# Twelve dense weight blocks between the mLSTM's parts turned into seven block products

## The chip, the cores and the metric

One Trainium2 chip, one of its eight cores. The metric is the device time of one execution in microseconds; of several executions the median is taken.

## The reference, cut to what matters

One step of a hybrid decoder layer, D_MODEL 1024, on 544 tokens: a prompt of 512 and eight sample sequences of 4, float32.

```python
u = x * (1 + scale) + shift                       # adaLN from c
z, xbc, dt, q, k, v, ig, fg, og, up, gl = split(u @ w_in)
y_ssd  = rms_norm(ssd_scan(conv(xbc), dt, ...) * silu(z))      # Mamba-2, chunks of 128
h      = mlstm_scan(q, k, v, log i, log f, C0, n0, m0)         # 4 heads x 256, chunks of 128
y_m    = head_norm(h) * mlstm_norm_w * sigmoid(og)
y_pool = pool_mix(up, ...)
g      = sigmoid(gl + gate_b)                                  # three gates a channel
merged = g0 * (y_ssd @ w_br_ssd) + g1 * (y_m @ w_br_mlstm) + g2 * (y_pool @ w_br_pool)
x = layer_norm(ALPHA * x + (1 + gate) * (merged @ w_out))      # then a mixture of 16 experts
```

The mLSTM is a recurrence over chunks for the prompt, and over the given states C0 (8 sequences x 4 heads x 256 x 256) for the samples. The change concerns three products of u: `og` (qkvo blocks 12 to 15), the gates g0 (`gate0`) and g1 (`gate1`).

## The kernel before, in words

Activations lie transposed (features on partitions, 544 tokens along the row). Weights come as blocks of 1024 x 256 (1 MB) through a ring of four buffers (`weight_block`): a block is loaded when the block four places ahead of it in ORDER has been used. A block gives two output tiles (mi = 0, 1) of 128 features x 544 tokens; a row of tokens is done in two halves of 272.

A block is multiplied in one of two ways. **Dense** (`dense_part`): for each tile 8 steps of the sum over features (kt) times 2 halves, 32 matmuls of 272 columns, into PSUM banks 0 and 1 (tile 0) or 2 and 3 (tile 1); the evicting engine frees them by `acc_free`. **Seven products** (`fast_block`): the block and the activations are cut in 2 x 2 corners and multiplied by seven quarter products of 4 matmuls, 28 in all. It needs sums of weight corners (XT1, XT2, XT4 and one in place: four adds on GpSimd, `sum_weights`), sums of activation corners (the forms F5, F6, F7, F3: four VectorE instructions, `make_forms`, made once for many blocks), and sums of the products: ScalarE keeps product 1 (`fast_keep`) and evicts the first output quarter (`fast_c11`), VectorE makes five sums (`fast_second`, `fast_third`, `fast_last`). Before, z, xbc, qkvo 0 to 11 and br1 are done by seven products; up, gate2, br2, gate0, br0, qkvo 12 to 15 and gate1 are dense.

**Order of the work.** Each engine has one instruction stream, in the order in which the program text writes it; semaphores join them. On TensorE: adaLN blocks; gates of the recurrences; z and xbc; the SSD scan with dense blocks as fill; twelve qkvo blocks (QKV); then the mLSTM. Its prompt part has eight steps s (4 chunks c x 2 pairs of heads g): `ml_front` (transposes of k and v), `ml_scores`, `ml_mid` (numerators), `ml_states` twice, `ml_back` (transposes of the result). Between them stands fill: STEP_FILL units in four gaps, a unit being two matmuls of a dense block. Even steps have a gate0 block as fill, odd steps a br0 block. The sample part has four heads (`sample_head`), each with 29 units of qkvo 12 to 15 and gate1 as fill (HEAD_FILL: 6 behind the scores, 14 among the 16 state products, 7 ahead of the transposes, 2 behind them). The last 9 units come behind the heads. Then four br1 blocks, each with ada blocks ahead of it, out blocks, router, experts.

In a step VectorE makes, in this order: keys (`ml_keys`), exponents (`ml_exponents`), weights (`ml_weights`, L2055, behind ScalarE's exponential), two state updates (`ml_update`, L2090), the denominators and moments (`head_outputs`, to L2072, which sets `ml_h`), two more updates, `head_norm` (L2077, L2080, sets `ml_hn`), and `ml_finish` (L2100, sets `ml_out`). TensorE waits for `ml_hn` ahead of `ml_back` (L1064). In a sample head VectorE makes `sample_inputs` (to L2144), 16 state updates (L2153), `head_outputs`, `head_norm`, two products with the gate (L2163, L2165) and the result (L2169).

Behind the heads VectorE makes the forms for br1 (L1694 to L1697). GpSimd loads the rows of norms (L646 to L648, `rows1_loaded`) behind the sums of br1 0; VectorE's `row_pieces` (L2182) waits for them, and TensorE's `ada_spread` (L795, L796) for `row_pieces`. The merges of gate1 are L2200 and L2201.

## Time and profile before

| | us |
|---|---|
| median of 3 runs (lowest, highest) | 1363.52 (1362.84, 1366.95) |
| the profiled execution: its time, its span | 1365.61, 1363.4 |
| TensorE busy in it (matmul) | 1280.0 (94%) |
| TensorE busy with weight loads | 930.1 (68%) |
| VectorE, ScalarE, GpSimd busy | 610.6 (45%), 245.2 (18%), 284.9 (21%) |
| chain of waits: TensorE, VectorE, DMA | 78%, 10%, 9% of the span |
| dense line L721: matmul instructions | 1792 |
| seven-product line L741: matmul instructions | 1456 |

Engines are named PE (TensorE), PEld (its weight loads), DVE (VectorE), ACT (ScalarE), POOL (GpSimd), SP (the queue of weights). A float32 matmul shows as two instructions. An arrow in square brackets is idle time of the engine just ahead of an instruction and what ended it. Spans are us from the start of the span; the time of an execution is 2.2 us above its span here.

### The profile page before, as it was taken

To read this page: it belongs to the slowest core of one execution; us is meant where nothing else is said; L and a number is where in the kernel's file an instruction comes from. 1 tells how busy PE (TensorE), PEld (TensorE's weight loads), DVE (VectorE), ACT (ScalarE), POOL (GpSimd) and SP (SyncE) were. 2 spreads that over 40 slices of the span, in tenths; PEclk is the share of its full clock that TensorE was granted. 3 is DMA by queue.
4 is the path that set the end of the run, shared out by engine and by line. 5 is a ranking of instruction groups with operands and counts; after the bars stand their busy time and mean duration, and the time that the engine had idled before them with its cause. 6 is when DMAs were issued, how large, how long until landed. Compare 5 with 4: busy or idle time off the path is not lost.

```text
span 1363.4 us, 15094 instructions
## 1 busy us (share of the span) xinstructions
PE 1280.0 (94%) x5956; PEld 930.1 (68%) x5956; DVE 610.6 (45%) x1095; ACT 245.2 (18%) x379; POOL 284.9 (21%) x302
## 2 busy tenths in 40 slices
PE   5899999999999999999999999997999999999964
PEld 2577878777777888888888767675768744444421
DVE  0786654665357132235545434453364473111117
ACT  1121221121111100012223122210001111111114
POOL 0434326860002243310000001133110010000020
PEclk9999999999999999999999999999999989999987
DMA  9621322122523221222122345529471544999843
GB/s 386 250 93 64 125 68 96 52 90 80 201 93 130 87 88 68 100 95 85 52 77 74 129 151 186 180 99 337 176 315 72 205 155 168 352 363 339 323 151 132
DMA packets 46611, 214.23 MB, mean 157 GB/s; under 512 B 5456, under 2 KB 19120, under 8 KB 32328
## 3 DMA queue, kind: packets, MB, share of 16 engines
q1 hardware_dynamic: 32720, 158.18, 32.0%
q0 software_dynamic: 13824, 55.13, 11.7%
q8 instruction: 46, 0.75, 0.2%
q14 instruction: 21, 0.17, 0.0%
HBM read 181.60 MB, written 32.05 MB: 157 GB/s over the span
## 4 chain that ended last, share of the span: by engine, by line
PE 78%; DVE 10%; DMA 9%; ACT 1%; POOL 1%; issue 1%; SPq 0%; DVEq 0%; ACTq 0%; POOLq 0%
PE PS L721 27%; PE PS L741 21%; PE PS L1270 6%; PE PS L1171 4%; PE PS L1288 3%; DMA proj<-in_wexp 3%; DMA ring<-in_wstream 3%; DMA G<-in_rowv 1%; PE PS L1192 1%; PE PS L1116 1%; PE PS L901 1%; PE PS L870 1%; PE PS L784 1%; PE PS L1056 1%; DMA ring<-in_wexp 1%
## 5 line engine op out<-in xcount | busy, mean ns | idle before, releaser
L721 PE MATMUL PS<-uT,ring 128*128 128x272 f32 x1280 | 308.1, 395 | 0.0
L721 PEld LDWEIGHTS PS<-uT,ring 128*128 128x128 f32 x1280 | 239.1, 190 | 59.7 <-issue 13.9
L721 PE MATMUL PS<-proj,ring 128*128 128x272 f32 x512 | 121.5, 393 | 1.6 <-ACT proj L1459 1.6
L721 PEld LDWEIGHTS PS<-proj,ring 128*128 128x128 f32 x512 | 96.3, 190 | 22.9 <-ACT proj L1459 2.1
L741 PE MATMUL PS<-uT,ring 128*128 128x272 f32 x352 | 90.0, 399 | 6.3 <-DVE proj L1697 3.9
L524 POOL TENSOR_TENSOR work<-ring 128x512 f32<-128x512 f32 x26 | 33.9, 1305 | 234.2 <-PE PS L741 173.1
L741 PEld LDWEIGHTS PS<-uT,ring 128*128 128x128 f32 x352 | 67.3, 192 | 21.7 <-issue 6.1
L741 PE MATMUL PS<-proj,ring 128*128 128x272 f32 x288 | 73.7, 402 | 1.7 <-DVE proj L1713 1.2
L524 POOL TENSOR_TENSOR work<-work,ring 128x512 f32<-128x512 f32 x52 | 73.9, 1421 | 2.0
L1270 PE MATMUL PS<-proj,work 128*128 128x512 f32 x160 | 70.7, 595 | 3.3 <-DMA proj<-in_wexp 3.3
L741 PEld LDWEIGHTS PS<-proj,ring 128*128 128x128 f32 x288 | 55.2, 194 | 16.3 <-issue 3.6
L741 PE MATMUL PS<-proj,work 128*128 128x272 f32 x256 | 63.3, 393 | 0.0
L1171 PE MATMUL PS<-ring,merged 128*128 128x256 f32 x256 | 57.3, 381 | 0.0
L741 PEld LDWEIGHTS PS<-proj,work 128*128 128x128 f32 x256 | 49.0, 191 | 10.3
L2345 DVE TENSOR_TENSOR work<-work,PS 128x256 f32<-128x256 f32 x16 | 6.7, 421 | 109.9 <-ACT work L1623 109.9
L1270 PEld LDWEIGHTS PS<-proj,work 128*128 128x128 f32 x160 | 29.6, 190 | 37.8 <-issue 36.2
L1171 PEld LDWEIGHTS PS<-ring,merged 128*128 128x128 f32 x256 | 47.9, 190 | 7.5 <-issue 1.2
L741 PE MATMUL PS<-work,ring 128*128 128x272 f32 x192 | 47.9, 392 | 0.0
L741 PE MATMUL PS<-work 128*128 128x272 f32 x192 | 47.9, 392 | 0.0
L673 POOL DMA_INDIRECT work<-u_rows,ridx x16 | 15.3, 956 | 152.8 <-PE PS L1261 124.6
L1270 PE MATMUL PS<-ring,work 128*128 128x512 f32 x96 | 43.8, 610 | 1.6 <-DMA ring<-in_wexp 1.6
L741 PE MATMUL PS<-uT,work 128*128 128x272 f32 x176 | 43.9, 392 | 0.0
(491 smaller groups left out, 1766.3 us busy)
## 6 DMA issues: line engine op xcount, KB each, us to landing
ring<-in_wstream SPq DMA_DIRECT2D x79, 1024.0 KB, 4.9
proj<-in_wexp SPq DMA_DIRECT2D x10, 3072.0 KB, 13.4
ring<-in_wexp SPq DMA_DIRECT2D x6, 3072.0 KB, 12.4
expert_rows<-proj SPq DMA_DIRECT2D x16, 512.0 KB, 13.2
proj<-in_caug POOLq DMA_DIRECT2D x10, 514.0 KB, 6.3
out_cm_s<-proj POOLq DMA_DIRECT2D x10, 514.0 KB, 4.5
...
```

The source lines that it names most:

```text
L524: g_.tensor_tensor(dst, x, y, ALU.add).then_inc(weight_sums, 1)
L673: pool.indirect_dma_start(X3[b % NBUF], None, u2rows, bass.IndirectOffsetOnAxis(ap=ridx[:, b:b + 1], axis=0)).then_inc(x_got[b % NBUF], 16)
L721: last = mm(acc(mi)[:, h, :], wblk(b % RING, kt, mi), rhs[:, kt, h * HALF:(h + 1) * HALF], start=kt == 0, stop=kt == KT - 1)
L741: last = mm(PS[:, bank, 0:HALF], w[:, q, :], x[:, q, :], start=first and q == 0, stop=q == 3, skip_group_check=True)
L784: last = mm(PS[32 * j:32 * j + 32, 4 + n % 2, 0:256], cTs[:, kt, :], (ahead(b) if b < RING else ring[:, b % RING, :])[:, kt * 256:(kt + 1) ...
L870: last = mm(PS[:, 4, (h - 8 * g) * 64:(h - 8 * g + 1) * 64], Es[:, h * P:(h + 1) * P], xdt[:, h * 64:(h + 1) * 64], start=True, stop=True)
L901: last = mm(acc(n % 2)[:, h, :], ring[:, b0 % RING, (g * 2 + k) * 256 + m * P:(g * 2 + k) * 256 + m * P + P], upt[:, 2 * g + k, h * HALF:( ...
L1056: mm(PS[:, 6 + k, 0:257], kw[:, h * 256 + k * P:h * 256 + (k + 1) * P], vaug[:, h, :], start=True, stop=True).then_inc(ml_st, 1)
L1116: mm(PS[:, 5 + m % 3, 0:257], km[32 * r:32 * r + 32, jh, k * P:(k + 1) * P], vs[32 * r:32 * r + 32, :], start=True, stop=True, tile_positi ...
L1171: last = mm(PS[:, 2 * (c % 2) + i // 2, i % 2 * 256:i % 2 * 256 + 256], merged[:, kt, t0:t0 + P], ring[:, b % RING, kt * 256:(kt + 1) * 25 ...
L1270: last = mm(PS[:, 2, :], XT3[b % NBUF][:, kt, :], E3[b % NBUF][:, kt * 512:(kt + 1) * 512], start=kt == 0, stop=kt == KT - 1)
L1288: last = mm(PS[:, 4 + n, :], HT3[b % NBUF][:, f * P:(f + 1) * P], E3[b % NBUF][:, 4096 + f * 1024 + n * 512:4096 + f * 1024 + (n + 1) * 51 ...
```

## The change

Twelve blocks (gate0, qkvo 12 to 15, gate1) become seven-product blocks. A unit is still two matmuls, so a block has 14 units in place of 16: gate0 steps have fill of 2, 6, 4, 2 units, a head 27 units (5 ahead of its transposes), and 1 unit stands behind the heads. `fast_block` is split into units (`fast_part`), and each product waits only for what it reads. VectorE's five sums for these blocks are written into its stream among the mLSTM's work, ScalarE's evictions likewise (sigmoids then run in place over the finished tiles); GpSimd's sums of weights go into the loop that moves the C states, for br1 0 too.

The forms of u for these blocks lie in G (`scan_forms`): two are copied in QKV, one is made at its end, and F7 stays where it overwrites a quarter of uT, after the last dense use of uT. Kept product and partial sums lie in the output tile itself (`parts_of`), so C11 is evicted after part 3 is made. Late weight sums share a tile with the router's tables. br1's loads of rows stand ahead of the remaining sums and wait for gate1's last product; br1 0's last sums stand ahead of the wait for the rows. z 0's sums are written earlier among the row operations.

```diff
-FILL = ([x for i in range(4) for x in (("gate0", i), ("br0", i))] + [("qkvo", 12 + i) for i in range(4)]
-        + [("gate1", i) for i in range(4)])
-STEP_FILL = (2, 6, 4, 4)
-AFTER_SCAN, HEAD_FILL = 3, (6, 14, 7, 2)
+STEP_BLOCKS = [x for i in range(4) for x in (("gate0", i), ("br0", i))]
+HEAD_BLOCKS = [("qkvo", 12 + i) for i in range(4)] + [("gate1", i) for i in range(4)]
+FILL = STEP_BLOCKS + HEAD_BLOCKS
+STEP_FILL = ((2, 6, 4, 2), (2, 6, 4, 4))
+FAST_UNITS = 14
+AFTER_SCAN, HEAD_FILL = 3, (6, 14, 5, 2)
...
+SCAN_BLOCKS = [("gate0", i) for i in range(4)] + HEAD_BLOCKS
+FAST_BLOCKS = IN_BLOCKS + QKV_BLOCKS + SCAN_BLOCKS + BR1_BLOCKS
...
+        f7 = uT[:, 0:4, HALF:NT]
...
+        def parts_of(name, i):
+            return out_quarter(name, i, 0, 0), out_quarter(name, i, 0, 1), out_quarter(name, i, 1, 0)
...  GpSimd
+            sum_weights("gate0", 0)
             pool.wait_ge(group_done, product(*QKV_BLOCKS[-1], 7))
             for i in range(NCB):
                 if i == 2:
+                    for k in range(1, 4):
+                        sum_weights("gate0", k)
+                    sum_weights(*HEAD_BLOCKS[0])
                     pool.wait_ge(ml_rep, 1)
...
             for i in range(16):
+                if i % 4 == 0:
+                    sum_weights(*HEAD_BLOCKS[i // 2 + 1])
                 pool.wait_ge(ml_updone, i + 1)
...
+                if i % 4 == 3:
+                    sum_weights(*(HEAD_BLOCKS + BR1_BLOCKS)[i // 2 + 1])
...
             pool.wait_ge(ml_out, NS + 4)
-            sum_weights("br1", 0)
+            pool.wait_ge(group_done, product("gate1", 3, 7))
             for i in range(3):
                 pool.dma_start(rows_p[i], rowv[:, i, :]).then_inc(rows1_loaded, 16)
...  TensorE
+            def fast_part(name, i, x, first, last_):
+                made = {"z": 0, "xbc": 0, "br1": 11}.get(name, 8 if (name, i) in SCAN_BLOCKS else 4)
+                for u in range(first, last_):
+                    k, half = u // 2, u % 2
+                    if half == 0:
+                        if k == 0:
+                            wait_block(b)
+                            if n:
+                                pe.wait_ge(c11_out, n)
+                            if behind_dense:
+                                pe.wait_ge(acc_free[0], ACCS[name, i] // 2 + 1)
+                        elif k == 1:
+                            pe.wait_ge(weight_sums, WSUMS * n + 2)
+                            pe.wait_ge(forms_ready, made + 2)
+                            if n:
+                                pe.wait_ge(sums_out, SUMS * (n - 1) + 2)
+                        elif k == 2:
+                            pe.wait_ge(p1_kept, n + 1)
+                        elif k == 3:
+                            pe.wait_ge(weight_sums, WSUMS * n + 3)
+                            pe.wait_ge(forms_ready, 8 if made == 4 else made + 3)
+                            pe.wait_ge(sums_out, SUMS * n + 1)
...                       # k 4: sums of the block before, acc_free[1]; k 5: fourth weight sum
+                        else:
+                            pe.wait_ge(forms_ready, 11 if made == 8 else made + 4)
+                            pe.wait_ge(sums_out, SUMS * n + 3)
...
-            fast_emptied(FAST[QKV_BLOCKS[-1]] + 1)
...  ScalarE
             def fast_c11(name, i):
                 act.wait_ge(group_done, product(name, i, 3))
+                act.wait_ge(sums_out, SUMS * FAST[name, i] + 2)
...
+            def scan_sigmoids(name, i):
+                n = FAST[name, i]
+                act.wait_ge(c11_out, n + 1)
+                act.wait_ge(sums_out, SUMS * (n + 1))
+                for m in range(2):
+                    t = out_tile(name, i, m)
+                    nc.scalar.activation(t, t, ACT.Sigmoid, ...)
...
             for s, (c, g) in enumerate(STEPS):
+                if name == "gate0":
+                    act.wait_ge(gate_used, 8 + 2 * i - 1 if i else 8)
+                    fast_keep(name, i)
                 act.wait_ge(ml_d, s + 1)
                 do(nc.scalar.activation(e, e, ACT.Exp), ml_exp)
+                if name == "gate0":
+                    fast_c11(name, i)
                 act.wait_ge(ml_h, s + 1)
                 do(nc.scalar.activation(sd, sd, ACT.Sqrt, ...), ml_sd)
+                if name == "gate0":
+                    scan_sigmoids(name, i)
...
+                for j, (name, i) in enumerate(HEAD_BLOCKS):
+                    for at, evict in ((2, fast_keep), (8, fast_c11), (FAST_UNITS, scan_sigmoids)):
+                        if emptied[0] < FAST_UNITS * j + at <= u:
+                            evict(name, i)
...  VectorE, start
             make_forms(uT, in_forms)
+            fast_second("z", 0)
...
             do(v.tensor_scalar(G[0:68, 4, :], G[0:68, 3, :], 0.0, None, ALU.is_equal))
-            fast_second("z", 0)
+            fast_third("z", 0)
...  VectorE, ahead of QKV and in it
+            dve.wait_ge(group_done, done("gate2", 3, 1))
+            do(v.tensor_tensor(F7, corner(uT, 0, 1), corner(uT, 0, 0), ALU.subtract), forms_ready)
             merge_half(2, 6)
...
+                if n in (5, 6):
+                    do(v.tensor_copy(scan_forms[n - 5], qkv_forms[n - 5]), forms_ready)
+                if n == 11:
+                    do(v.tensor_tensor(scan_forms[3], corner(uT, 1, 0), scan_forms[1], ALU.subtract), forms_ready)
...  VectorE, the steps (each sum under: if name == "gate0")
                 ml_weights(s)
+                    fast_second(name, i)
+                    fast_part3(name, i)
                 ml_update(s, 0)
                 head_outputs(s, P, 2 * g, 2, 4, c, hs)
+                    fast_c22(name, i)
                 ml_update(s, 1)
+                    fast_c21(name, i)
                 head_norm(s, P, 2 * g, 2, hs)
+                    fast_c12(name, i)
                 ml_finish(s)
...  VectorE, the heads
+            def sums_until(u):
+                for j, (name, i) in enumerate(HEAD_BLOCKS):
+                    for at, add_up in ((4, fast_second), (8, fast_part3), (10, fast_c22), (12, fast_c21), (FAST_UNITS, fast_c12)):
+                        if summed[0] < FAST_UNITS * j + at <= u:
+                            add_up(name, i)
...
                         m = 4 * q + r
+                        if m % 3 == 0:
+                            sums_until(head_start(h) + HEAD_FILL[0] + min(m, HEAD_FILL[1]))
...
+                sums_until(head_start(h))
                 sample_inputs(h)
...
                 head_norm(n, L, h, 1, hs)
+                sums_until(head_start(h) + sum(HEAD_FILL[:3]))
...
+                fast_last("br1", i)
                 if i == 0:
                     dve.wait_ge(rows1_loaded, 16 * 7)
-                row_pieces(N_ADA_FIRST + 3 * i)
-                fast_last("br1", i)
+                    row_pieces(N_ADA_FIRST)
```

## Rows read from the trace of the kernel before

**Rows 1.** Busy time by stage: stretch, length, then each engine's busy us (instructions), clock, DMA

```profile
598.00:768.00 170.00, 169.53 (x828) 143.68 (x828) 88.60 (x232) 46.88 (x56) 0.85 (x2) 1.00 0.24 76
768.00:905.00 137.00, 136.64 (x746) 95.90 (x747) 56.95 (x148) 32.58 (x43) 16.35 (x31) 1.00 0.51 167
```

**Rows 2.** Chain of waits, QKV stage: start us, length us, what ran

```profile
469.11 128.35 PE PS L741 x560
```

**Rows 3.** Timeline of the second gate0 step: start us, length us, engine, line, operation

```profile
653.45 0.17 DVE L2072 COPY xs<-xs 128x2 f32<-128x2 f32 x1
...
654.06 1.00 DVE L2090 SCALAR_TENSOR_TENSOR work<-work,wpb,PS 128x257 f32<-128x257 f32 x2 [0.45 <-PE PS L1056]
...
655.41 0.86 DVE L2080 TENSOR_SCALAR xs<-xs 128x256 f32<-128x256 f32 x2
...
657.89 0.60 PE L1064 MATMUL PS<-C,xs 128*128 128x128 f32 x4
```

**Rows 4.** Timeline, VectorE beside GpSimd's adds (66 to 84, 942) and without (967)

```profile
66.48 1.67 DVE L1746 TENSOR_TENSOR G<-G 68x544 f32<-68x544 f32 x1
67.53 1.75 POOL L524 TENSOR_TENSOR ring<-ring 128x512 f32<-128x512 f32 x1
...
68.19 0.44 DVE L1718 TENSOR_TENSOR proj<-PS,work 128x272 f32<-128x272 f32 x1
...
79.11 1.04 DVE L1767 TENSOR_TENSOR mp<-G 4x1 f32<-4x1 f32 x1
...
83.73 0.15 DVE L1767 TENSOR_TENSOR mp<-G 4x1 f32<-4x1 f32 x1
...
942.93 1.71 DVE L2201 TENSOR_TENSOR merged<-merged,proj 128x544 f32<-128x544 f32 x1
...
967.38 0.72 DVE L2201 TENSOR_TENSOR merged<-merged,proj 128x544 f32<-128x544 f32 x1
```

**Rows 5.** Timeline of sample head 0, and a sigmoid of head 2

```profile
769.19 5.77 PE L721 MATMUL PS<-uT,ring 128*128 128x272 f32 x24
...
772.67 0.18 DVE L2144 TENSOR_TENSOR work<-work,PS 32x32 f32<-32x32 f32 x1
...
795.50 6.68 PE L721 MATMUL PS<-uT,ring 128*128 128x272 f32 x28
...
798.67 0.40 DVE L2080 TENSOR_SCALAR xs<-xs 32x256 f32<-32x256 f32 x1
...
844.03 1.28 ACT L1542 ACT_TABLE_LOAD   x1 [0.65 <-PE PS L721]
845.32 0.62 ACT L1542 ACTIVATE proj<-PS 128x544 f32<-128x544 f32 x1
```

**Rows 6.** Timeline behind the heads, from the forms to br1 1

```profile
912.02 2.24 DVE L1695 TENSOR_TENSOR proj<-proj 128x1088 f32<-128x1088 f32 x1
...
920.34 0.71 ACT L1548 ACTIVATE proj<-PS,V 128x544 f32<-128x544 f32 x1 [6.62 <-PE PS L721]
...
923.05 0.55 POOL L648 DMA_DIRECT2D G<-in_rowv  x1
...
940.32 0.42 DVE L2182 SCALAR_TENSOR_TENSOR work<-PS,work 128x256 f32<-128x256 f32 x1 [7.06 <-DMA G<-in_rowv]
...
951.21 3.83 PE L741 MATMUL PS<-proj,ring 128*128 128x272 f32 x8
```

**Rows 7.** Timeline of the start: z 0's first product, and VectorE around it

```profile
53.36 3.72 PE L741 MATMUL PS<-uT,ring 128*128 128x272 f32 x8 [3.94 <-DVE proj L1697]
...
58.21 0.44 DVE L1737 TENSOR_SCALAR G<-G 68x544 f32<-68x544 f32 x1 [3.29 <-ACT G L1376]
...
72.88 0.44 DVE L1705 TENSOR_TENSOR work<-PS,work 128x272 f32<-128x272 f32 x1
```

**Rows 8.** Timeline, first instructions of QKV and of the mLSTM's steps

```profile
442.28 2.07 PE L741 MATMUL PS<-uT,ring 128*128 128x272 f32 x8 [1.14 <-DVEq L1875]
...
598.13 0.63 PE L1017 MATMUL PS<-C,proj 128*128 128x128 f32 x4 [0.69 <-DVE proj L1723]
```

207 lines of the change are left out of this document (107 added, 100 removed).

## The prediction

> **What bounds the kernel now.** I read the page first, then busy times by stage, then the chain of waits, then timelines around each place that the diff touches. The page (its busy line stands in the table ahead): TensorE is busy for 1280 of 1363.4 us, so a saving must take work from TensorE or close one of its few gaps. By stage [rows 1]: in the mLSTM's eight steps (598 to 768) TensorE is idle for 0.5 of 170 us, in the four sample heads (768 to 905) for 0.4 of 137. VectorE and ScalarE follow it there; the twelve dense blocks are what TensorE does between the mLSTM's parts. The chain prices them: 560 matmul instructions of 272 columns without a pause, 128.35 us, so 0.2292 each [rows 2]; those 560 are seven-product blocks, so such blocks can run without loss. One fp32 matmul is two instructions. The kernel deals work out in units of two matmuls: 4 x 0.2292 = 0.917 us. A dense block has 16 units, a seven-product block 14.
>
> **The change, part by part** (minus is time gained)
>
> **A. Fewer units.** 12 blocks x 2 units x 0.917 = -22.0 us: 8 units in the steps, 16 in the heads and behind them. TensorE ends last in both stages, so this is gain until VectorE, ScalarE or GpSimd is late. Rows 2 hold the same products with the same sums behind them. What they don't show is sums that stand in VectorE's queue among the mLSTM's own work; B and C follow that queue.
>
> **B. The four gate0 steps.** I take the second, whose c is 1 (the third and fourth repeat it). Its fill in front of `ml_back` shrinks from 4 units to 2. Now VectorE ends the heads' normalisation (L2080) at 656.27 and TensorE starts `ml_back` (L1064) at about 657.9 [rows 3], a slack of 1.6. Two sums of 0.44 (L1718 at [rows 4]; about 0.47 with the step to the next) come ahead of L2080: C22 behind L2072 (ends 653.62), which just fits before L2090, and C21 behind L2090 (ends 655.06). L2080 so ends near 656.7, while TensorE is free at 657.9 - 1.8 = 656.1 to 656.2: a wait of 0.5. For the first step, with a shorter chain, 0.35. Sum +1.9. The last sum (C12) and `ml_finish` then take 2 us and stand under 4 transposes, `ml_front` and 2 units. Ends: 0 if sums fit gaps, +7.3 if all of the 8 units is waited for.
> The added waits: `fast_keep` stands ahead of the exponential on ScalarE, but its product is ready before the exponents are; C11 waits for part 3 with only the square root behind it; the sigmoids wait for all five sums with `values` and the next exponential behind them, needed some 5.5 us later (6 units).
>
> **C. The four sample heads.** VectorE's sums stand between `sample_inputs` and the state updates, and behind `head_norm`. Where a block's second or fifth sum falls due early, TensorE waits. Unit numbers decide; a head is now 27 units and a block 14, so the place shifts.
> Head 0: its block needs the second product's sum after 3 units, 769.2 + 2.8 = 772.0; VectorE gets there when L2144 is done at 772.85, then 0.47: +1.4. [rows 5] Behind the updates the next block needs C22 after 3 of the 5 units: 795.5 + 2.8 = 798.3; `head_norm` (L2080) ends at 799.07, then 0.47: +1.2. [rows 5]
> Head 1: the same wait falls due a unit later, +0.4. Head 2: ScalarE keeps product 1 only behind the exponential, +0.2. Head 3: two sigmoids with a table load come ahead of that exponential, 1.28 + 2 x 0.62 = 2.5 [rows 5] against some 1.4 of slack: +1.1.
> GpSimd's adds of `head` blocks overlap two-input VectorE work in two heads: the size is unknown, between 0 and 1 per meeting ([rows 4]: L2201 takes 1.71 under an add, 0.72 without); I take +0.7. Sum +5.0, ends 0 and +10. Queued behind GpSimd's new sums are the stores and loads of C states; a state loaded there is read one head (34 us) later, which covers a delay of 5 to 8 us.
>
> **D. Behind the heads.** 8 of A's units stood here and covered `make_forms` and GpSimd's sums for br1 0. The sums move into head 3. The four forms (up to 2.24 us each [rows 6], the first less) now run beside the two ada blocks, and each product waits only for its own: F5 and F6 are ready some 5 us after gate1's end, and the second product comes at about 6.8; hidden, with 1.8 to spare. New ahead of br1 0: ScalarE makes two sigmoids after the last sum, then the ada copy: now 0.71 [rows 6], then 1.28 + 2 x 0.71 + 0.5 after the last product, so br1 0 starts 2 us later against gate1's end. That costs nothing while the rows of norms are later still: now their last load is issued at 923.05, lands before 940.32, and br1 1 starts at 951.21 [rows 6]. GpSimd's seven loads now wait for gate1's last product. GpSimd is free about 2 us after it (the four sums of br1 0, up to 1.75 each [rows 4], start with the fifth product's end), so they aren't issued earlier against that point. What shrinks is the 10.9 us from landing to br1 1: two sums of 0.47 go ahead of the wait, some merges lose GpSimd's add beside them (1.7 to 0.72 each, two of four), about 2 + 0.9. Taken: -3.0. Ends: 0 (the loads land 3 us later) and -6 (GpSimd free at once). This is beyond the 8 units in A.
>
> **E. The start.** z 0's first product no longer waits for the four forms, so TensorE starts as the gate matmuls end (about 49.4, 4 us earlier) instead of 53.36; the wait of 3.94 goes [rows 7]. VectorE's queue is the chain there. Its idle 3.29 us ahead of L1737 [rows 7] waits for ScalarE, which waits in its queue for z 0's first product; that comes before VectorE asks. VectorE then reaches z 1's first sum at about 68.7 instead of 72.88 [rows 7]: idle -2.5, adds of GpSimd no longer over L1746 (1.67 [rows 4], 0.72 for the 544 columns of L2201) -1.5 to -2.2, and one new wait for product 5 of 0.5. That is at most -4.2, at least 0, if the chain closes on another wait. Taken: -3.0.
>
> **F. Two waits that go.** QKV's first block waited 1.14 for the second dense accumulator, which it now needs four products later; the scan's first transposes waited 0.69 for the last block's sum, which they don't read [rows 8]. -1.8. F7 overwrites a quarter of uT and waits for gate2's last half; two merges are queued behind it, but the squares' sums ahead of it keep VectorE past that half, so it costs nothing; without that cover it would cost one form, 2.2 us. The two copies and one form added to VectorE in QKV (0.7, 0.7, up to 2.2) lie in a stage where it is a quarter busy; the last delays the first step's keys, with 0.3 us to spare in front of its fourth product.
>
> Results as their own part buffers, and weight sums in another tile, change addresses and no count. **Sum:** -22.0 + 1.9 + 5.0 - 3.0 - 3.0 - 1.8 = -22.9 us. The profiled execution took 1365.6 us (span 1363.4 and 2.2 around it), 2.1 above the median of the three runs (1363.5). From its own time: 1342.7; from the median, which is what the changed kernel will be held to: **1340.6**.
>
> **Rules against it.** ScalarE's row shows a table load of 1.28 us and the activation right behind it [rows 5]. The Trainium skill (ScalarE: Activation LUTs, What ACT_TABLE_LOAD costs) counts a drain as well, 2.66 us for every switch; by that head 3 would wait 1.4 longer and the sum be -21.5. The trace shows no such drain. The Trainium skill (SBUF — State Buffer, Who interferes with whom) says that a VectorE instruction with two SBUF inputs and a GpSimd instruction that reads SBUF block each other for the whole instruction. The rows agree, as to the excess and as to L1718, which reads PSUM and keeps 0.44 under an add [rows 4]; rival 3 is that rule at its worst.
>
> **Rivals.**
> 1. *VectorE's queue takes over the steps and heads.* For it: B's slack is only 1.6 us per step and C's waits rest on tenths. Against it: VectorE is busy for 89 and 57 us of 170 and 137 [rows 1], so it catches up at once. B at +7.3 and C at +10 leave -12.5: 1351.0.
> 2. *The gaps outside the scan don't close:* D and E give 0, as VectorE's chain at the start ends on another wait and the rows land later. For it: the row loads go out no earlier against gate1's end. Then -16.9: 1346.6.
> 3. *Slower: GpSimd's 48 adds hold up the chain.* They move beside the mLSTM. A tiny two-input VectorE instruction (L1767, 4x1) takes 1.04 us under an add and 0.15 without [rows 4]; L2062, L2063 and the exponents in every step are of that kind. If each add delays the path by 0.9, 48 x 0.9 = +43: 1384. It decides against the change from 26 delayed adds on. Against it: adds start after product 5, behind L2062 and L2063 of that step, and the sums read PSUM.
> 4. *It doesn't do what it says:* the 24 units are saved but a step's block and its neighbour wait for each other's banks (C11 now needs part 3, the next block needs C11), as much as they save: about 1362, no change. Against it: part 3 comes three products (5.5 us) ahead of the next block.
>
> **How the numbers follow.** Forecast (1335 to 1347) 0.62; rival 1 0.16; rival 2 0.12; rival 3 0.04; rival 4 0.06. 0.3% is 4.1 us, about what can be told from no change. Faster 0.91, same 0.05, slower 0.04. Range 1331 to 1352: below, D and E at their ends (-6, -4.2) with C at half of its price; above, rival 1.
>
> **What would show it.** Right: instructions of the dense line fall from 1792 to 1024 while the seven-product line gains 672; the steps and heads shrink by 16 units (14.7 us) less some 7 us of waits, the rest goes behind them; TensorE idle 0.3 to 0.6 us ahead of `ml_back` in gate0 steps alone; two waits near 1.3 us in head 0, on a sum of VectorE's; about 3 us less from the rows' landing to br1 1; z 1's first sum near 69. Wrong: idle time ahead of `ml_mid` or of a fourth product in the steps (rival 1), L2072 or `head_norm` over 1 us long under GpSimd's adds (rival 3), or matmuls of the new blocks further apart than 0.23 us.

## The result, and the profile of the changed kernel

The changed kernel takes 1353.77 us (median of four runs, 1351.06 to 1354.39) against 1365.2 for the kernel before: a ratio of 0.9914, with an interval of 0.989 to 0.9937. It is faster, by 11.4 us (0.9%), half of the 22.9 forecast, and 1.8 us above the upper end of the range.

The matmuls went as counted: the dense line (L742 here) has 1024 instructions where it had 1792. What the forecast has wrong is found by cutting both profiled executions at the same places of TensorE's stream and comparing the pieces. Every length below is a difference of two start times of TensorE; the first row counts from the span's start, the last to its end.

| stretch | before, us | changed, us | difference | forecast |
|---|---|---|---|---|
| span's start to z 0's first product | 53.36 | 50.39 | -2.97 | E, -3.0 in this row and the next |
| to xbc 0's fourth product | 34.90 | 37.33 | +2.43 | (in the row above) |
| to the scan's first transposes | 509.87 | 506.68 | -3.19 | F, -1.8 |
| eight steps, to head 0 | 170.23 | 169.94 | -0.29 | -7.3 + 1.9 = -5.4 |
| four heads, to gate1's end | 151.87 | 148.75 | -3.12 | -14.7 + 5.0 = -9.7 |
| to br1 1's first product | 30.98 | 25.02 | -5.96 | D, -3.0 |
| to the end of the span | 412.19 | 413.69 | +1.50 | 0 |
| sum | 1363.4 | 1351.8 | -11.6 | -22.9 |

So the steps and the heads with the units behind them, which lose 24 units (22.0 us) of work, became only 3.4 us shorter. Before, TensorE had next to no idle time there [rows 1]. Now it has. Busy time by stage, first of the kernel before, then of the changed one (stretch, length, busy us of PE, PEld, DVE, ACT and POOL, clock, DMA share, GB/s; the steps, then the heads to gate1's end):

```profile
598.13:768.36 170.23, 169.53 (x828) 143.65 (x828) 88.79 (x233) 46.88 (x56) 0.72 (x2) 1.00 0.24 76
768.36:920.23 151.87, 151.87 (x812) 107.98 (x813) 67.75 (x158) 35.59 (x47) 25.22 (x36) 1.00 0.49 160
```

```profile
594.40:764.34 169.94, 163.88 (x797) 136.88 (x795) 103.87 (x256) 44.27 (x60) 22.77 (x20) 1.00 0.25 76
764.34:913.09 148.75, 140.26 (x749) 96.19 (x749) 82.28 (x193) 38.79 (x61) 56.86 (x62) 0.99 0.48 164
```

TensorE's busy time fell by 5.7 and 11.6 and its idle time grew by 5.4 and 8.5; VectorE is busy for 15 us more in each stage, GpSimd for 22 and 32. The waits of TensorE in steps and heads (line, whose end it waited for, us in all, times, longest) say on whom:

```profile
PE PS L796 <- DVE proj L1763: 5.2, 3, 2.6
PE PS L796 <- DVE gs L1763: 2.9, 4, 0.7
PE PS L1108 <- DVE xs L2143: 2.5, 4, 0.6
PE PS L796 <- ACT proj L1395: 1.5, 2, 0.9
PE PS L796 <- DVE proj L1751: 1.3, 1, 1.3
```

L796 is a product of `fast_part`, L1763 the sum C22, L1751 the second sum, L2143 `head_norm`, L1395 ScalarE's kept product, L1108 `ml_back`. C22 alone accounts for 8.1 us: the seventh product adds into the bank that C22 reads, so it cannot start until C22 is done. These waits are longer than the list says, because TensorE's last matmul before a wait is drawn out to its modelled end. By starts, a wait of 0.73 costs 0.89, as the next section shows.

Two theories can explain late sums. *Theory 1, the adds:* GpSimd's sums of weights, which now run beside the mLSTM, hold VectorE's instructions up. *Theory 2, the order:* the sums stand at the wrong places of VectorE's queue, whatever GpSimd does.

### The profile page after: what moved, and what is told of

The parts are those of the page before. It is cut to its first block, busy times and chain, and to the rows that moved or that the text cites. A ratio compares the mean times of both kernels' runs of the same rounds, so it can differ in the third digit from the quotient of the medians.

```text
span 1351.8 us, 15196 instructions
## 1 busy us (share of the span) xinstructions
PE 1256.9 (93%) x5860; PEld 910.3 (67%) x5860; DVE 638.5 (47%) x1158; ACT 247.0 (18%) x399; POOL 342.5 (25%) x350
## 3 DMA queue, kind: packets, MB, share of 16 engines
q0 software_dynamic: 13824, 55.13, 11.4%
## 4 chain that ended last, share of the span: by engine, by line
PE 75%; DVE 12%; DMA 9%; ACT 2%; issue 2%; POOL 1%; SPq 0%; DVEq 0%; ACTq 0%; POOLq 0%
PE PS L796 30%; PE PS L742 17%; PE PS L1314 6%; PE PS L1215 4%; DMA proj<-in_wexp 3%; PE PS L1332 3%; DMA ring<-in_wstream 3%; PE PS L1160 1%; DMA G<-in_rowv 1%; PE PS L900 1%; DMA ring<-in_wexp 1%; PE PS L931 1%; PE PS L814 1%; PE PS L1090 1%; PE PS L849 1%
## 5 line engine op out<-in xcount | busy, mean ns | idle before, releaser
L796 PE MATMUL PS<-uT,ring 128*128 128x272 f32 x736 | 186.0, 399 | 6.5 <-ACT proj L1395 4.0
L796 PEld LDWEIGHTS PS<-uT,ring 128*128 128x128 f32 x736 | 139.1, 192 | 40.6 <-issue 6.0
L742 PE MATMUL PS<-proj,ring 128*128 128x272 f32 x512 | 121.5, 393 | 1.6 <-ACT proj L1504 1.6
L742 PE MATMUL PS<-uT,ring 128*128 128x272 f32 x512 | 120.7, 393 | 0.0
L742 PEld LDWEIGHTS PS<-uT,ring 128*128 128x128 f32 x512 | 96.4, 190 | 23.9 <-issue 5.2
L742 PEld LDWEIGHTS PS<-proj,ring 128*128 128x128 f32 x512 | 96.3, 190 | 22.9 <-ACT proj L1504 2.1
L534 POOL TENSOR_TENSOR shared<-ring 128x512 f32<-128x512 f32 x16 | 20.4, 1275 | 235.7 <-PE PS L796 189.0
L796 PE MATMUL PS<-proj,ring 128*128 128x272 f32 x288 | 71.9, 395 | 1.8 <-DVE proj L1763 1.3
L534 POOL TENSOR_TENSOR work<-ring 128x512 f32<-128x512 f32 x22 | 28.5, 1293 | 172.4 <-PE PS L796 172.3
L796 PEld LDWEIGHTS PS<-proj,ring 128*128 128x128 f32 x288 | 54.1, 190 | 15.4 <-issue 4.3
L534 POOL TENSOR_TENSOR work<-work,ring 128x512 f32<-128x512 f32 x44 | 60.0, 1363 | 1.7
L1314 PEld LDWEIGHTS PS<-proj,work 128*128 128x128 f32 x160 | 29.9, 192 | 39.3 <-issue 36.5
L534 POOL TENSOR_TENSOR ring<-ring 128x512 f32<-128x512 f32 x38 | 50.3, 1324 | 0.0
L796 PE MATMUL PS<-G,shared 128*128 128x272 f32 x192 | 49.7, 397 | 0.0
L796 PE MATMUL PS<-work 128*128 128x272 f32 x192 | 47.9, 392 | 0.0
L796 PE MATMUL PS<-uT,work 128*128 128x272 f32 x176 | 43.9, 392 | 0.0
```

Of the source, the lines that this page charges most:

```text
L534: g_.tensor_tensor(dst, x, y, ALU.add).then_inc(weight_sums, 1)
L742: last = mm(acc(mi)[:, h, :], wblk(b % RING, kt, mi), rhs[:, kt, h * HALF:(h + 1) * HALF], start=kt == 0, stop=kt == KT - 1)
L796: last = mm(PS[:, bank, 0:HALF], w[:, q, :], t[:, q, :], start=new and q == 0, stop=q == 3, skip_group_check=True)
L1314: last = mm(PS[:, 2, :], XT3[b % NBUF][:, kt, :], E3[b % NBUF][:, kt * 512:(kt + 1) * 512], start=kt == 0, stop=kt == KT - 1)
```

## The steps: late sums, and what GpSimd holds up

The second gate0 step of the changed kernel, VectorE, GpSimd and TensorE in order of time (start, length, operation):

```profile
649.28 1.27 POOL L534 TENSOR_TENSOR shared<-shared,ring 128x512 f32<-128x512 f32 x1
649.43 1.03 PE L1100 MATMUL PS<-work 128*128 128x257 f32 x4
649.52 1.05 DVE L2135 COPY xs<-xs 128x2 f32<-128x2 f32 x1
650.61 0.44 DVE L1763 TENSOR_TENSOR gs<-PS,gs 128x272 f32<-128x272 f32 x1
651.19 2.07 PE L796 MATMUL PS<-G,ring 128*128 128x272 f32 x8 [0.73 <-DVE gs L1763]
652.91 0.86 DVE L2143 TENSOR_SCALAR xs<-xs 128x256 f32<-128x256 f32 x2
653.91 0.63 PE L1108 MATMUL PS<-C,xs 128*128 128x128 f32 x4 [0.65 <-DVE xs L2143]
```

L2135 is L2072 of [rows 3], a copy of two elements per partition. It took 0.17 us and now takes 1.05: it ends when the add that runs beside it ends (649.28 + 1.27 = 650.55). C22, queued behind it, ends at 651.05. Without those 0.88 us it would have ended at 650.17. TensorE asks for it at 649.43 + 0.87 (four matmuls of 257 columns, start to start) = 650.30 and starts at 651.19: 0.89 lost. `ml_back` then loses 0.89 more (651.19 + 1.83 = 653.02, start at 653.91), together nearly the two units saved.

Copies that an add holds stood in the trace of the kernel before as well, at a place where the forecast did not look. L1814, a copy of 35 elements per partition, takes 0.18 us alone and 0.98 to 1.01 beside an add, and ends with it:

```profile
100.01 0.18 DVE L1814 COPY merged<-merged 128x35 f32<-128x35 f32 x1
123.27 1.27 POOL L524 TENSOR_TENSOR work<-work,ring 128x512 f32<-128x512 f32 x1
123.58 1.00 DVE L1814 COPY merged<-merged 128x35 f32<-128x35 f32 x1
```

**GpSimd's adds later.** The weight sums for a gate0 block wait until the gate0 step before it is over, so that they run in the br0 step.

```diff
                     for k in range(1, 4):
+                        pool.wait_ge(ml_out, 2 * k - 1)
                         sum_weights("gate0", k)
+                    pool.wait_ge(ml_out, 7)
                     sum_weights(*HEAD_BLOCKS[0])
```

> GpSimd's weight sums for gate0 1, 2, 3 and for the heads' first block wait until the gate0 step before them is finished, so that its adds run in the br0 steps. Theory 1 (the adds hold up VectorE): the copy ahead of C22 (L2135) falls from 1.04-1.16 to 0.17 us in the four gate0 steps, C22 is done 0.9 earlier, the wait ahead of the seventh product (0.71 to 0.73 us in each) goes, and TensorE's transposes of the result come 0.9 earlier: 4 x 0.9 = -3.5 us, about 1350.3. Theory 2 (the order of VectorE's queue alone): C22 is late whatever GpSimd does, the waits stay: 1353.8. If the br0 steps have no room for the adds, they get longer by up to 0.9 each and the gain is given back.

Measured: 1350.34 us, ratio to before 0.9887 (0.9836 to 0.9937). The interval is wide, since the experts' part differs by some us from run to run, so the length of the stage decides. From transposes to transposes a gate0 step takes 20.28, 20.29 and 20.28 us where the changed kernel has 21.16, 21.16 and 21.19; a br0 step stays at 21.33. The second gate0 step of this kernel:

```profile
649.31 0.17 DVE L2137 COPY xs<-xs 128x2 f32<-128x2 f32 x1
```

```profile
650.10 2.07 PE L798 MATMUL PS<-G,ring 128*128 128x272 f32 x8
652.82 0.63 PE L1110 MATMUL PS<-C,xs 128*128 128x128 f32 x4 [0.65 <-DVE xs L2145]
```

(The line numbers of `fast_part` and behind are two higher here.) The copy is back at 0.17, the seventh product waits no more, and the step is 0.88 shorter: theory 1, at its forecast size. The wait ahead of `ml_back` (0.65) is still there: that part is not GpSimd's.

**C21 behind `head_norm` as well.**

```diff
-                if name == "gate0":
-                    fast_c21(name, i)
-                else:
+                if name != "gate0":
                     merge_half(0, 2 * i)
                 head_norm(s, P, 2 * g, 2, hs)
                 if name == "gate0":
-                    fast_c12(name, i)
+                    fast_last(name, i)
```

> The steps alone: GpSimd's adds wait for the end of the gate0 step as in the run with the late sums, and VectorE's C21 comes behind head_norm. With the adds away a gate0 step is 20.28 us from transposes to transposes, where 21.22 of before less two units (1.83) would be 19.39. Theory 2 (order of VectorE's queue) puts the 0.9 that is left on C21 (0.47) ahead of head_norm, with TensorE's wait of 0.65 ahead of the transposes of the result: 19.4 to 19.8 per step, so the three steps and the first gain 3 x 1.4 to 1.8 against the changed kernel, some -6 us in all. Theory 1 (the adds alone) has nothing left to gain: 20.3.

Measured: 1347.65 us, ratio 0.987 (0.984 to 0.9901). A gate0 step takes 19.80 us; the eight steps together 164.43 us in place of 169.94. `ml_back` waits 0.17:

```profile
648.58 0.86 DVE L2145 TENSOR_SCALAR xs<-xs 128x256 f32<-128x256 f32 x2
649.47 0.44 DVE L1774 TENSOR_TENSOR gs<-PS,gs 128x272 f32<-128x272 f32 x1
649.58 0.63 PE L1110 MATMUL PS<-C,xs 128*128 128x128 f32 x4 [0.17 <-DVE xs L2145]
```

L1774 (C21) is now behind L2145 (`head_norm`). So both theories hold in the steps. A gate0 step of before less two units would be 21.22 - 1.83 = 19.39 us, and the changed kernel's is 1.77 longer: 0.88 of it is the adds, 0.48 the place of C21, and 0.41 is left.

**The held copy left out.** If the adds hold up just that copy, it is enough to remove it: ScalarE's square root can read the variances where the statistics left them.

```diff
-                do(v.tensor_copy(hs[0:L, 9 * nh:10 * nh], mv[:, :, 1]), ml_h)
...  ScalarE
-                do(nc.scalar.activation(sd, sd, ACT.Sqrt, ...), ml_sd)
+                do(nc.scalar.activation(sd, var, ACT.Sqrt, ...), ml_sd)
```

> VectorE's copy of the variances (L2135), which GpSimd's adds hold up by 0.9 us in each gate0 step, is left out: ScalarE's square root reads the variances where the statistics left them. GpSimd's adds stay where they are. Theory 1 in its narrow form (the adds hold that one instruction, and the statistics, the reciprocals and the sums that read PSUM run beside them at their own length): a gate0 step falls from 21.15 to 20.1-20.3 us as it did with the adds moved away, a br0 step and a head by 0.0 to 0.2: -4 us, 1349.8. Rival (whatever stands under the add is held): the next instruction takes the 0.9 us and the step stays at 21.0 or more: 1353.

Measured: 1350.37 us, ratio 0.9894 (0.9867 to 0.9922), but a gate0 step takes 21.00 us. The narrow form of theory 1 falls in the steps. C22 is now early, and the add catches a later instruction:

```profile
652.81 1.27 POOL L534 TENSOR_TENSOR shared<-shared,ring 128x512 f32<-128x512 f32 x1
652.83 0.17 DVE L2139 RECIPROCAL xs<-xs 128x2 f32<-128x2 f32 x1
653.03 1.65 DVE L2142 TENSOR_SCALAR xs<-xs 128x256 f32<-128x256 f32 x2
```

The reciprocal runs at its own length beside the add, and `head_norm` (0.86 above) takes 1.65. The wait moved from the seventh product to `ml_back` (5.8 us in four waits). The 4.1 us that this kernel gained in the heads (144.63) came with two things seen there: its wait in head 0 was 2.24 and no stretch of matmuls at TensorE's lower clock followed (the next section shows one), and an add in head 1 started behind the first product with the gate. The second came with the copy in place too. In the run with the later adds, which keeps the copy, the same product in head 1 starts in the same 0.01 us as the add, keeps its 0.69 and stretches the add to 1.83, and TensorE's wait behind it is 0.92, where it is 2.02 in the changed kernel. There the add starts 0.01 us ahead of the product, and the product takes 1.80. So part of this gain hangs on which of the two starts first; what the missing copy, 0.14 us long in the heads, adds to it was not tested.

## The heads: both at once, and the clock

The end of head 0 in the changed kernel (C22 of qkvo 13, L1763, stands behind `head_norm`, L2143, and the product with the gate, L2249):

```profile
794.00 2.00 PE L796 MATMUL PS<-uT,shared 128*128 128x272 f32 x8
795.59 1.12 DVE L2249 TENSOR_TENSOR proj<-proj 128x512 f32<-128x512 f32 x1
796.23 1.60 POOL L534 TENSOR_TENSOR shared<-shared,ring 128x512 f32<-128x512 f32 x1
796.93 1.04 DVE L2143 TENSOR_SCALAR xs<-xs 32x256 f32<-32x256 f32 x1
798.01 0.44 DVE L1763 TENSOR_TENSOR proj<-PS,proj 128x272 f32<-128x272 f32 x1
798.59 2.91 PE L796 MATMUL PS<-G,ring 128*128 128x272 f32 x8 [2.59 <-DVE proj L1763]
801.78 2.73 PE L796 MATMUL PS<-uT,ring 128*128 128x272 f32 x8
```

L2249 took 0.69 and L2143 0.40 before [rows 5 has the second]; beside the adds the two take 1.07 longer in all. And eight matmuls that take 2.00 us elsewhere take 2.91 and 2.73: the granted clock fell behind the wait to 0.50, the lower of its two levels, 1.2 GHz (stretch, length, then the engines; the clock is the third number from the end):

```profile
800.00:802.00 2.00, 2.00 (x7) 1.11 (x6) 0.39 (x1) 0.00 (x0) 0.33 (x1) 0.50 0.00 0
```

**All new adds but the first block's made small**: 4 columns in place of 512, which leaves out most of the sums of weights; waits and counts stay.

```diff
-                add(XT1, quarter(b, 0, 0), quarter(b, 0, 1))
+                add(cut(XT1), cut(quarter(b, 0, 0)), cut(quarter(b, 0, 1)))
...                       # cut = t[:, :, 0:1] for all of SCAN_BLOCKS but the first; the other three adds likewise
```

> GpSimd's sums of weights for the twelve new blocks but the first are made of 4 columns in place of 512, so part of the computation is left out; the waits and counts stay. It shows what GpSimd's adds cost in all. Theory 1 (the adds hold up VectorE): L2135 falls to 0.17 us in the steps, head_norm from 1.04 to 0.40 and the product with the gate from 1.12 to 0.69 in head 0; the steps gain 3.5 us, the heads 2 to 4: about 1347. Theory 2 (order of VectorE's queue alone): under 1 us is gained, 1353. What still waits after it is the order's share.

Measured: 1345.31 us, ratio 0.9856 (0.981 to 0.9902); a gate0 step 20.27 (20.28 with the adds moved, so moving them took away all that they cost), heads 143.45 in place of 148.75. In this order of the queues the adds cost 3.6 us in the steps and 5.3 in the heads. In head 0 the instructions have their old lengths, and the wait is 1.52, near the 1.2 that the forecast made of the order alone; no half clock follows it:

```profile
790.74 0.69 DVE L2250 TENSOR_TENSOR proj<-proj 128x512 f32<-128x512 f32 x1
791.65 0.40 DVE L2144 TENSOR_SCALAR xs<-xs 32x256 f32<-32x256 f32 x1
792.67 2.07 PE L797 MATMUL PS<-G,ring 128*128 128x272 f32 x8 [1.52 <-DVE proj L1764]
```

**C22 ahead of `head_norm`, and the product with the gate behind it**, adds as they are:

```diff
                 head_outputs(n, L, h, 1, 4, c, hs)
+                sums_until(head_start(h) + sum(HEAD_FILL[:2]) + 2)
+                head_norm(n, L, h, 1, hs)
                 dve.wait_ge(og_ready, 2 * h + 2)
                 do(v.tensor_tensor(proj[:, 2 * h, 0:TP], ...))
-                head_norm(n, L, h, 1, hs)
```

> In the heads C22 comes ahead of head_norm and of the first product with the gate, and that product behind head_norm. Theory 2 (the order of VectorE's queue): the waits ahead of a seventh product at the end of heads 0 and 1 (2.59 and 2.02 us) fall below 0.5, and with the first of them goes the stretch at half clock behind it (800 to 803): -4 to -6 us, about 1349. Theory 1 (the adds alone): head_norm keeps its 1.04 us under an add (0.40 without), TensorE waits for it instead at the transposes of the result, and no more than 2 us are gained: 1352.

Measured: 1350.49 us, ratio 0.9893 (0.9848 to 0.9938); heads 144.89. Theory 2's waits went as forecast (2.59 to 0.18, 2.02 to none, no half clock), theory 1's did not come. But 3.9 us were gained and not 4 to 6 in full, since a new wait took a part: the next head's first transposes wait for the head's result (L2257; by the program text, since the profile names no releaser and shows "issue"), which stands behind a product with the gate that takes 1.64 beside the adds, 0.69 without.

```profile
794.44 1.64 DVE L2251 TENSOR_TENSOR proj<-proj 128x512 f32<-128x512 f32 x1
798.44 0.41 PE L1137 MATMUL PS<-C,work 128*128 128x128 f32 x2 [1.15 <-issue]
```

**The whole order of the heads.** The two products with the gate, which nothing needs before br1, move into the next head's state updates; the second sums of the blocks that begin with heads 0 and 1 into `sample_inputs`; ScalarE keeps a block's first product ahead of the sigmoids of the block before.

```diff
+                if h:
+                    gate_products(h - 1)
                 sample_states(h)
                 head_outputs(n, L, h, 1, 4, c, hs)
+                sums_until(head_start(h) + sum(HEAD_FILL[:2]) + 2)
+                head_norm(n, L, h, 1, hs)
...
+                if h == 3:
+                    gate_products(h)
                 sums_until(head_start(h) + sum(HEAD_FILL[:3]))
...                       # the second sums in sample_inputs; ScalarE: keeps first, then sigmoids
```

> The heads alone, GpSimd's adds as they are: C22 ahead of head_norm, the two products with the gate of a head moved into the next head's state updates (the last head's behind head_norm), the second sums of the blocks that begin with heads 0 and 1 inside sample_inputs, and ScalarE keeps a block's first product ahead of the sigmoids of the block before. From the first transposes of head 0 to the end of gate1 the changed kernel takes 148.75 us, before less 16 units would be 137.2. Theory 2 (order of the queues): 138 to 140, -9 to -11 us, about 1343.5. Theory 1 (the adds hold up VectorE wherever its work stands): the heads keep the 5.3 us that the small adds saved, so 143 to 145, -4 to -6: 1348.5.

Measured: 1342.03 us, ratio 0.9847 (0.9803 to 0.9891); heads 140.07, with GpSimd's adds untouched (`head_norm` of head 0 still takes 1.38 under one, and TensorE's wait there is 0.18). Theory 2 for the heads: with the right order the adds cost next to nothing, since what they hold up is no longer what TensorE waits for next. The waits that are left, 0.88 and 1.04 us in heads 2 and 3, are for ScalarE's kept product.

## The start

Here E failed. TensorE did start 3 us earlier, and lost 2.4 of them before xbc 0:

```profile
59.83 0.44 DVE L1763 TENSOR_TENSOR proj<-PS,proj 128x272 f32<-128x272 f32 x1 [1.39 <-PE PS L796]
60.30 1.42 DVE L1796 TENSOR_TENSOR G<-G 68x544 f32<-68x544 f32 x1
69.54 3.61 PE L796 MATMUL PS<-uT,ring 128*128 128x272 f32 x8 [2.49 <-ACT proj L1395]
70.58 0.44 DVE L1751 TENSOR_TENSOR proj<-PS,proj 128x272 f32<-128x272 f32 x1
```

z 1's third product (69.54) waits for ScalarE's kept product, and runs at half clock behind that wait. VectorE's chain has two new delays: it waits for z 0's fifth product (1.39) and meets GpSimd's add at L1796.

The half clock does not come every time. Nine profiled executions have this start unedited, and each has a wait of 2.49 to 2.52 us there. In five of them, this one among them, the clock fell, and the stretch took 37.33 to 37.56 us; in the other four it did not, and the stretch took 35.83 or 35.84. One of the four, the run with C22 ahead of `head_norm`:

```profile
68.94 2.10 PE L796 MATMUL PS<-uT,ring 128*128 128x272 f32 x8 [2.50 <-ACT proj L1395]
```

So an edit of the start has to be compared with both: 35.83 at full clock, about 37.5 at half.

**ScalarE keeps z 1's first product ahead of z 0's last evictions.**

```diff
-            z_rest(0)
             fast_keep("z", 1)
+            z_rest(0)
```

> At the start ScalarE keeps z 1's first product ahead of z 0's last two sigmoid-weighted quarters, which stood ahead of it. Theory A (ScalarE's queue ends the wait of z 1's third product): its wait of 2.49 us goes and with it the product at half clock (3.61 in place of 2.0); VectorE's two waits for z 1's products (0.22 and 1.39 us) go, and xbc 0's fourth product comes 1.6 us earlier than 87.72: 1352.2. Theory B (VectorE's chain of row operations is what ends last here): TensorE waits at the next sum instead, and xbc 0's fourth product stays at 87.7: 1353.8.

Measured: 1354.88 us in all, ratio 0.992 (0.9891 to 0.9948). z 0's first product to xbc 0's fourth took 35.64 us in place of 37.33. That is the 1.6 us of theory A in number, but not by its mechanism: the third product's wait is gone, and the next product waits for VectorE's second sum instead, which is the mechanism of theory B.

```profile
71.65 2.07 PE L796 MATMUL PS<-proj,ring 128*128 128x272 f32 x8 [2.32 <-DVE proj L1751]
```

What is missing from 37.33 is the half clock, which did not come in this execution. Against the four executions without it the edit gains 0.2 us (35.83 to 35.64). A later kernel with the same edit (all edits together, below) has the same wait, the clock fell behind it, and the stretch took 37.28:

```profile
69.95 2.98 PE L798 MATMUL PS<-proj,ring 128*128 128x272 f32 x8 [2.30 <-DVE proj L1756]
```

So VectorE's chain is what ends last here, and the 1.69 us of the one execution were luck.

**z 0's part 3 and C22 back behind the reciprocal**, with the edit above:

```diff
-            fast_third("z", 0)
             do(v.tensor_tensor(G[0:68, 3, :], G[0:68, 3, :], G[0:68, 4, :], ALU.add))
             do(v.reciprocal(G[0:68, 3, :], G[0:68, 3, :]))
+            fast_third("z", 0)
```

> The start: ScalarE keeps z 1's first product early, as in the run with that edit alone, and z 0's part 3 and C22 go back behind the reciprocal of the row operations, where they stood before. Theory (the early C22 cost VectorE's chain 1.6 us of waiting for z 0's fifth product and put the row operations under GpSimd's adds): the reciprocal ends near 62.2 in place of 65.3, z 0's last product waits some 1.8 us for C22, and z 1's second sum still comes 0.7 us earlier than with the first edit alone, so xbc 0's fourth product starts 35.0 us behind z 0's first (37.33 in the changed kernel, 35.64 with the first edit): 1351.4. Rival (the reordering was right, and only ScalarE's queue was in the way): 35.6 or more.

Measured: 1355.65 us in all, ratio 0.9922 (0.9893 to 0.9951); the stretch took 35.02 us, where 35.0 was expected. That is 0.6 less than with the first edit alone, both at full clock. TensorE now waits 1.70 for C22, and the wait of 2.3 us in z 1 is gone:

```profile
62.90 2.07 PE L796 MATMUL PS<-proj,ring 128*128 128x272 f32 x8 [1.70 <-DVE proj L1763]
```

So with both, E would have been -2.97 + 0.12 = -2.85, near its forecast. The total shows nothing of it: this execution's rows of norms landed 21.1 us behind gate1's end and br1 1 began at 30.2.

## Behind the heads

The changed kernel behind br1 0: last load of rows issued, first use, first merge, `ada_spread`, br1 1 (compare [rows 6]):

```profile
917.77 0.55 POOL L666 DMA_DIRECT2D G<-in_rowv  x1
932.00 0.42 DVE L2271 SCALAR_TENSOR_TENSOR work<-PS,work 128x256 f32<-128x256 f32 x1 [0.40 <-DMA G<-in_rowv]
932.91 0.72 DVE L2291 TENSOR_TENSOR proj<-proj,work 128x544 f32<-128x544 f32 x1
936.96 0.67 PE L825 MATMUL PS<-G,C 128*128 128x256 f32 x2 [0.82 <-DVE gs L2271]
938.11 2.10 PE L796 MATMUL PS<-proj,ring 128*128 128x272 f32 x8
```

The loads go out later against gate1's end, as forecast (4.68 us behind it, 2.82 before), and land a little earlier (18.9, not 20.1). From landing to br1 1 it is 6.1 us, where it was 10.9: all four merges are at 0.72, ahead of br1 1's adds.

**The order behind the heads put back**: br1 0's weight sums behind the heads, VectorE's wait for the rows ahead of br1 0's last two sums.

```diff
-                if i:
-                    row_pieces(N_ADA_FIRST + 3 * i)
-                fast_last("br1", i)
                 if i == 0:
                     dve.wait_ge(rows1_loaded, 16 * 7)
-                    row_pieces(N_ADA_FIRST)
+                row_pieces(N_ADA_FIRST + 3 * i)
+                fast_last("br1", i)
...  GpSimd
                 if i % 4 == 3:
-                    sum_weights(*(HEAD_BLOCKS + BR1_BLOCKS)[i // 2 + 1])
+                    if i < 15:
+                        sum_weights(*HEAD_BLOCKS[i // 2 + 1])
...
             pool.wait_ge(ml_out, NS + 4)
+            sum_weights("br1", 0)
             pool.wait_ge(group_done, product("gate1", 3, 7))
```

> The order behind the heads is put back: GpSimd's weight sums for br1 0 behind the heads and ahead of the loads of rows, VectorE's wait for the rows ahead of br1 0's last two sums. Theory (the order is what the stage gained by): four adds of 1.27 us start at 911.6 in place of the heads, the loads go out 2.3 us later and land 2.3 later, two sums (0.95) stand behind them: br1 1 begins 3 us later against gate1's end than the 25.0 us of the changed kernel, and a stretch at half clock behind the wait costs up to 2.3 more: +3 to +5.5, about 1358. Rival (the stage gained because the transfer itself was shorter, 14.2 against 17.2 us, or because the adds of br1 1 miss the merges): 0 to +1.5 us, 1354.5.

Measured: 1358.9 us, ratio 0.9961 (0.9934 to 0.9987): br1 1 begins 28.99 us behind gate1's end, 4.0 later than in the profiled execution of the changed kernel, within what the theory expected, and then runs its first product at half clock.

```profile
919.18 0.55 POOL L668 DMA_DIRECT2D G<-in_rowv  x1
931.99 0.42 DVE L2273 SCALAR_TENSOR_TENSOR work<-PS,work 128x256 f32<-128x256 f32 x1 [5.16 <-DMA G<-in_rowv]
938.84 1.19 PE L827 MATMUL PS<-G,C 128*128 128x256 f32 x2 [3.75 <-DVE gs L2273]
940.96 4.00 PE L798 MATMUL PS<-proj,ring 128*128 128x272 f32 x8
```

One execution beside one other is weak here. Twelve profiled executions have the changed order behind the heads; in them the rows land 18.9 to 21.5 us behind gate1's end, and br1 1 starts 25.0 to 30.2 behind it. So the fair comparison is at an equal landing. Here the rows landed 20.0 us behind gate1's end; in the five executions of the changed order that landed at 20.0 to 20.2, br1 1 starts at 26.1 to 26.3. The order put back costs 2.7 to 2.9 us against these, part of it at half clock.

One part of the expectation missed: the loads went out 2.5 us later (7.21 us behind gate1's end), and the landing stayed inside the 18.9 to 21.5 of the changed order. The landing does not follow the issue. What sets it stays open; no run here varied the traffic beside it.

## All edits together

Steps, heads and the first product kept early, in one kernel:

> The edits of the steps, the heads and the start (first product kept early) together. Theory 2 with the rest of theory 1 taken away in the steps: -6 in the steps, -9 in the heads, -1.6 at the start make 1337 from 1353.8; what the stages in front of the experts gain may be lost in part where the experts wait for their weights (the changed kernel lost 2.9 us there): 1337 to 1341. Theory 1: the heads keep 5 us, 1343.

Measured: 1341.47 us, ratio 0.9834 (0.9801 to 0.9868), 0.5 above the range expected. The heads took 140.07 again, the gate0 steps 19.8 each. The start took 37.28, as shown above: of the -1.6 counted for it next to nothing came.

Then with z 0's sums behind the reciprocal, the copy left out, and the sigmoids that fall due at a head's start put behind that head's exponential:

> All edits together: start, steps with late adds, C21 behind head_norm and no copy, heads with C22 ahead of head_norm, products with the gate in the next head, second sums inside sample_inputs, and the sigmoids that fall due at a head's start behind that head's exponential, so that ScalarE keeps the block's first product in time (it waited 0.88 and 1.04 us in heads 2 and 3). By the order of the queues: heads 137.5 to 138 us from the first transposes to gate1's end (140.07 with the edits before, 137.2 is before less its 16 units), gate0 steps 19.4 to 19.6, start -2.4: some 23 us off the changed kernel's stages ahead of the experts, less the run to run spread of the experts' part: 1332 to 1338. If something else bounds the heads, 140 and 1341.

Measured: 1334.95 us (six runs), ratio 0.9778 (0.9755 to 0.9801). This is faster than both kernels. The profiled execution is the slowest of the six (1343.86), so its stages are compared and not its total: gate0 steps 19.74, the start 35.28, and the heads:

```profile
756.83:894.20 137.37, 137.37 (x749) 95.74 (x749) 76.79 (x189) 35.42 (x58) 55.32 (x62) 1.00 0.52 177
```

TensorE is busy for all of the 137.37 us, while GpSimd spends 55.3 us beside it, as much as in the changed kernel (56.9). 151.87 less 16 units is 137.2. So the seven-product blocks cost the heads nothing that the order of the queues (with the copy, 0.14 us a head, left out) does not take away.

The changed kernel once more, beside it:

> The changed kernel once more, unedited, for its time beside the runs of this call and for how much its stages differ from execution to execution: gate0 steps 21.15, heads 148.7, from gate1's end to the ada block ahead of br1 2 38.1 us, out projection to the end 355 to 361; the half-clock stretch behind the wait of 2.5 us in z 1 and of 2.6 us in head 0 may or may not be there. 1353.8, between 1350 and 1356.

Measured: 1356.18 us, ratio 0.9921 (0.9897 to 0.9946), gate0 steps 21.16, heads 148.84, start 37.56, br1 1 26.34 behind gate1's end. The gate0 steps repeat within 0.04 us, the heads within 0.4 over the five executions that leave them unedited (148.75 to 149.09). The start does not repeat (35.83 to 37.56, by the clock), nor does the part behind the heads (25.0 to 30.2). From the first out product to the end, code that no kernel here changes, the executions take 355 to 361.5 us; the 1.5 us of the table's last row lie inside that spread.

## Why the forecast was half right

- **A, 22 us of matmuls less.** Right. The dense line lost the instructions that were counted. TensorE's busy time in steps and heads fell by 17.3 of the 22.0 us: 1.6 went to half clock in head 0, and the rest is the last matmul ahead of each wait, whose end the profile draws out (0.73 shown where 0.89 were lost). The saving was there; it was waited away.
- **B, +1.9 for the steps.** Wrong by 5.1; this is the first step that failed. It was the sentence that C22 "just fits before L2090". By the lengths of before it does, and C22 would have been done for the seventh product as well (650.17 against 650.30 in the second step), but the copy in front of it was taken at its 0.17 us. Beside an add it took 1.05. The seventh product's wait for C22, which is in the diff, was not weighed at all: the forecast looked only at `ml_back`. The adds make 3.6 of the 5.1. The other 1.5 is the wait ahead of `ml_back`, forecast at 0.5 a step and 0.89 by starts with the adds away; 0.14 of that is the time from the end of `head_norm` to TensorE's start (653.77 to 653.91 in the second step), which the forecast took as nothing.
- **C, +5.0 for the heads.** Wrong by 6.5. The places were right: 1.27 at head 0's start (1.4 forecast), C22 at the end of heads 0 and 1, ScalarE in heads 2 and 3. The order alone cost 6.2 us (143.45 with small adds against 137.2), where the terms beside the adds make 4.3. The term "+0.7" for the adds was the mis-sized one: they cost 5.3 us, 1.6 of it as half clock in head 0.
- **Rival 3** names the mechanism. The forecast priced it at +43 us and gave it 0.04, because it looked for instructions with two inputs in SBUF and found that these stand ahead of the adds. The trace shows that a copy and a tensor_scalar with one SBUF input are held as well (1.05 for 0.17, 1.04 for 0.40). The Trainium skill (SBUF — State Buffer, Who interferes with whom) says, further down in the list that the forecast cited, that copies and `tensor_scalar` can take the shared ports in their fast modes. Its rule that the one who issues first blocks the other for the whole instruction agrees with L2135, which ends with the add. The sign that the forecast set for this rival, L2072 or `head_norm` over 1 us long, is what came. **Rival 1**, at B +7.3 and C +10, has the size that came in these two terms, 7.0 and 11.5; the idle time stands ahead of the seventh product, though, not of the fourth or `ml_mid`, where it set its sign.
- **D, -3.0.** The mechanism was right: merges without adds beside them, and 6.1 us from landing to br1 1 in place of 10.9. The size of 6.0 is in part luck: of the twelve executions of the changed order the one in the table has the earliest br1 1. In the middle of the twelve (26.3) the gain is 4.7, against the one profiled execution of before. The half clock of before ([rows 6]: 951.21 took 3.83) is gone here and came back at br1 1 in three of the twelve.
- **E, -3.0.** Wrong by 2.5. VectorE is the chain, as said, but its new wait for product 5 was 1.57 with the one ahead of it, not 0.5, and it reached z 1's first sum at 70.58, not at 68.7. TensorE's wait of 2.5 us behind it in z 1 was not in the forecast, nor the half clock behind that wait: 1.5 of the 2.5 us, which come only in some executions. At full clock E is -2.0.
- **F, -1.8.** Both waits of [rows 8] are gone; the stretch gained 3.2. Over the executions of the changed kernel and the runs above it takes 505.0 to 508.0 us, against 509.87 in the one execution of before, so the sign is clear and the size is not tested.

One sum of the forecast does not come out: D and E at their ends with half of C's price make 1333.9, where the range's lower end was put at 1331. The miss lies at the other end.

## What to carry to other kernels

When work moves off the bounding engine and leaves small instructions in another engine's queue, cost each of them by the instruction in front of it at its length *under the new neighbours*, and list every wait that the diff adds on the bounding engine, not only the one that was last before. To learn what the neighbours do, look for any instruction of the same kind beside such work in the trace at hand, wherever it stands: the held copies were in the trace of before. Put what the bounding engine needs next ahead of what nobody needs soon: here that, not removing the contention, gave back all that the heads had lost. And compare stages by start times and over several executions: a total hides a gain of 1 us behind a later landing of one transfer, and one pair of executions made a gain of 0.2 us look like 1.7.

## What the chip showed unasked

- GpSimd's adds do not hold up everything. Beside one, statistics (0.43), their aggregate (0.18), reciprocals (0.17, and 3.55 for 544 columns) and sums that read PSUM (0.44) kept their lengths; a copy of 128x2 elements, tensor_scalar and tensor_tensor from SBUF to SBUF did not end before the add that was running when they started, in every such meeting of the fourteen traces but one kind: the copy of 32x1 in the heads kept its 0.14. With the held copy taken away, the add held the next instruction of these kinds.
- TensorE's clock fell to its lower level behind waits of 2.3 to 2.6 us: in all seven executions with the 2.6 us wait in head 0 (each 40.0 us long, against 38.07 in the run without the copy, where the wait was 2.24 and the clock stayed), in five of nine with the 2.5 us wait in z 1, and in one of two with a wait of 2.30 and 2.32 at the product behind it. Such a wait so costs up to 1.7 us more behind it; why only in some executions, no run here tells.
